# A hybrid decoder step: the samples' new sliding rows in two stores to scratch, and another order of loads around the first barrier

## The edit

The new keys and values of the samples go to a scratch tensor `s_new` in one store each. The sliding attention reads them from there, and two copies from scratch to the output windows are issued later, among the page loads of sample 2. Two of the sixteen pages of sample 0 are loaded behind the barrier, and the other two of the last four behind the latent stores. ScalarE copies the sample rows' query before the sliding values instead of after them, and VectorE's query waits for the values' sum (`z_whole`), which it makes itself just before. Behind the barrier, the four small constant loads are an event of their own, the samples' setup no longer comes nine events early on the queue, and the prompt's value load comes two events later.

```diff
+AHEAD_PAGES = 14
...
             store_kv(t)
-            pages(12, PAGES)
             t = Step.of(NT - 1)
             row = slice(SEQ, TOK)
             store(t, kr[0:NS, :], io["s_k_rope"], "kr_ok", "o_kr")
             store(t, cn[0:NS, Q_RANK:], io["s_kv_latent"], "cn_ok", "o_c")
+            pages(12, AHEAD_PAGES)
             store(t, dqk[0:NS, 0:HW], io["s_dq"][row, :], "dq_ok", "o_dq")
-            for b in range(DEC_B):
-                store(t, dqk[b * DEC_T:(b + 1) * DEC_T, HW:], io["s_win_k"][b, PAST - DEC_T:PAST, :], "dk_ok", "o_dk")
+            store(t, dqk[0:NS, HW:], io["s_new"][0], "dk_ok", "o_dk")
+            store(t, dv[0:NS], io["s_new"][1], "dv_ok", "o_dv")
             sp.wait_ge(S["o_k"], 16 * PT)
             sp.dma_start(early.causal, io["causal"][:, SEQ - 640:SEQ]).then_inc(early.sem["causal_in"], 16)
-            for b in range(DEC_B):
-                store(t, dv[b * DEC_T:(b + 1) * DEC_T], io["s_win_v"][b, PAST - DEC_T:PAST, :], "dv_ok", "o_dv")
             store(t, qm[0:NS], io["s_q"][row, :], "q_ok", "o_q")
-            for n in "o_c o_kr o_dq".split():
+            for n in "o_c o_kr o_dq o_dk".split():
                 sp.wait_ge(S[n], 16 * NT)
-            sp.wait_ge(S["o_dk"], 16 * (PT + DEC_B))
             sp.wait_ge(S["o_v"], 16 * PT)
...
                     low_up(t, 3)
+                    query(t)
                     sliding_value(t)
-                    query(t)
                     return
...
             def query(t):
                 dve.wait_ge(S["q_nope"], t.n + 1)
+                if samples(t):
+                    dve.wait_ge(S["z_whole"], 4)
...
-        early = self.early = [("setup",), ("load", 0, 0), ("load", 0, 1), ("load", 0, 2), ("load", 0, 3), ("pre_uk",), ("pre_qn",), ("pre_qr",), ("pre_new",),
+        early = self.early = [("setup",), ("const",), ("load", 0, 0), ("load", 0, 1), ("load", 0, 2), ("load", 0, 3), ("pre_uk",), ("pre_qn",), ("pre_qr",), ("pre_new",),
                               ("pre_lat", 0), ("pre_lat", 1), ("rows", 0)]
...
         if e[0] == "setup":
-            sp.wait_ge(self.at_start.sem["o_dv"], 16 * (PT + DEC_B))
+            sp.wait_ge(self.at_start.sem["o_dv"], 16 * NT)
...
             sp.dma_start(self.wuv, io["w_uv"]).then_inc(S["w_in"], 16)
+        elif e[0] == "const":
             for i in range(2):
                 sp.dma_start(self.fresh[i * NS:(i + 1) * NS, :], io["fresh"]).then_inc(S["const"], 16)
                 sp.dma_start(self.fold[i * NS:(i + 1) * NS, :], io["ident"][0:NS, 0:NS]).then_inc(S["const"], 16)
...
             for j in range(4 * h, 4 * h + 4):
-                if b:
+                if b or j >= AHEAD_PAGES:
                     self.at_start.load_page(sp, b, j, S[f"c_in{b % 3}{h}"], S[f"r_in{b % 2}{h}"])
+            if b == 2 and h == 0:
+                for i, n in enumerate(("s_win_k", "s_win_v")):
+                    sp.dma_start(io[n][:, PAST - DEC_T:PAST, :],
+                                 io["s_new"][i].rearrange("(b t) c -> b t c", t=DEC_T)).then_inc(io["moved"], 16)
...
 LATENT_LATER = {
-    "sync": {(1, "setup"): -9},
+    "sync": {(0, "load_v"): 2},
...
-        src, new = self.io[src][b], self.io[new][b]
+        src, new = self.io[src][b], self.io["s_new"][new][b * DEC_T:(b + 1) * DEC_T, :]
...
-                sp.dma_start(t[FAR_ROWS:FAR_ROWS + DEC_T, 0, :], new[PAST - DEC_T:PAST, :]).then_inc(self.S[fresh], 16)
+                sp.dma_start(t[FAR_ROWS:FAR_ROWS + DEC_T, 0, :], new).then_inc(self.S[fresh], 16)
```

More of the change, by code:

```diff
@@ L1867, in sync @@
                 self.ring.ready(sp, ("k_turn", 4 * (m - 2) + 3))
-            self.rows(sp, self.k[m % 2], "state_win_k", "s_win_k", m, f"k_in{m % 2}", f"k_new{m % 2}")
+            self.rows(sp, self.k[m % 2], "state_win_k", 0, m, f"k_in{m % 2}", f"k_new{m % 2}")
         elif e[0] == "load_v":
@@ L1872, in sync @@
                 sp.wait_ge(S["v_ok"], m - 1)
-            self.rows(sp, self.v[m % 2], "state_win_v", "s_win_v", m, f"v_in{m % 2}", f"v_new{m % 2}")
+            self.rows(sp, self.v[m % 2], "state_win_v", 1, m, f"v_in{m % 2}", f"v_new{m % 2}")
         elif e[0] == "ahead":
@@ L3281, in hybrid_decoder_step @@
     with ExitStack() as ctx:
-        io = {**io, "ident_sb": ctx.enter_context(nc.sbuf_tensor("ident_sb", [P, P], F32)), "moved": ctx.enter_context(nc.semaphore("moved")), "moves": 16 * 4 * MOVES}
-        for n, shape in (("s_a", (FC, P, A_COLS)), ("s_h", (NT, P, D_MODEL))):
+        io = {**io, "ident_sb": ctx.enter_context(nc.sbuf_tensor("ident_sb", [P, P], F32)), "moved": ctx.enter_context(nc.semaphore("moved")), "moves": 16 * (4 * MOVES + 2)}
+        for n, shape in (("s_a", (FC, P, A_COLS)), ("s_h", (NT, P, D_MODEL)), ("s_new", (2, NS, HW))):
             io[n] = nc.dram_tensor(f"scratch_{n}", shape, F32, kind="Internal").ap()
```

## What the kernel has to compute

```python
xn = rmsnorm(x, g_attn); z = xn @ w_in                # 1024 -> 416 + 3 * 512 columns
cq, ckv, kr, dq, dk, dv = split(z)                    # latent side | sliding side
q  = rmsnorm(cq, g_q_a) @ w_q_b                       # rope on part of q, on kr, dq and dk
# samples, latent side: cached pages of 128 rows, chosen by page_table, then the new rows
o_mla = softmax(q_lat @ concat(cache_ckv[page_table], ckv).T + ...) @ ...
# samples, sliding side: window of 2048 cached rows per sample, then the new 8
o_dil = dilated_attention(dq, concat(state_win_k, dk), concat(state_win_v, dv))
h = x + concat(o_mla, o_dil) @ w_out                  # then a gated MLP with a conv, residual, norm
# outputs among others: the window moved on by 8 rows
s_win_k = concat(state_win_k, dk)[:, -2048:]
s_win_v = concat(state_win_v, dv)[:, -2048:]
```

## Where the time went without the edit

| | before |
|---|---|
| time, median of three runs | 1721.24 us (1719.73 to 1721.5) |
| span of the profiled execution | 1725.7 us |
| TensorE busy | 1625.7 us (94%) |
| VectorE / ScalarE / GpSimd busy | 1128.5 (65%) / 779.4 (45%) / 887.1 us (51%) |
| mean granted TensorE clock | 0.965 of full speed |
| 16 DMA engines, share in use by the hardware queue | 54.1% |

### Its profile

One profiled execution on the slowest core, in us unless ns is written; L12 is line 12 of the kernel. 1 busy time (PEld: TensorE's weight loads), 2 busy tenths in 40 slices (PEclk: granted clock), 3 DMA queues, 4 the chain that ended last, 5 costly groups with the idle time before them and its releaser, 6 DMA issues. The chain is left out here.

```text
span 1725.7 us, 29397 instructions
## 1 busy us (share of the span) xinstructions
PE 1625.7 (94%) x10253; PEld 1461.3 (85%) x10253; DVE 1128.5 (65%) x1953; ACT 779.4 (45%) x1628; POOL 887.1 (51%) x781
## 2 busy tenths in 40 slices
PE   7999978999998799999989979999999999999997
PEld 6778867888887688888878779999999999888876
DVE  6533334767775667676643686775777776799886
ACT  5312214666676566666532243333333333433354
POOL 1000002656565278776830387776777775344464
PEclk9999995999999899999999989999999999999999
DMA  8366645232320856655576526566666665965532
GB/s 270 125 185 236 215 133 141 52 102 59 93 65 24 202 170 183 171 161 149 168 233 179 189 65 200 184 175 193 197 190 195 192 191 162 371 236 170 176 119 92
DMA packets 218160, 285.10 MB, mean 165 GB/s; under 512 B 36009, under 2 KB 140586, under 8 KB 212860
## 3 DMA queue, kind: packets, MB, share of 16 engines
q1 hardware_dynamic: 218018, 283.27, 54.1%
HBM read 235.66 MB, written 114.41 MB: 203 GB/s over the span
## 5 line engine op out<-in xcount | busy, mean ns | idle before, releaser
L2481 POOL TENSOR_TENSOR lead<-acc,lead 128x512 fp32r<-128x512 f32 x110 | 147.2, 1347 | 107.4 <-ACT lead L2613 107.4
L1112 POOL TENSOR_SCALAR a_pr<-a_pr,a_rden 128x256 f32<-128x256 f32 (+7 forms) x128 | 94.4, 749 | 197.7 <-DVE a_rden L1212 193.0
L817 PE MATMUL zp<-win_h,xT_h 128*128 128x512 f32 (+1 forms) x288 | 113.0, 393 | 3.3 <-DVE acc L668 3.3
L817 PE MATMUL zp<-win_l,xT_h 128*128 128x512 f32 (+1 forms) x288 | 111.8, 388 | 0.0
L2613 ACT CAST lead<-acc 128x512 fp32r<-128x512 f32 x105 | 64.9, 620 | 101.0 <-PE z_ps L3139 61.0
L1153 ACT ACTIVATE a_pr<-a_pr,a_nm 128x256 f32<-128x256 f32 (+7 forms) x128 | 98.6, 772 | 22.0 <-DVE a_nm L1206 21.3
L2671 ACT CAST lead<-d_ring 128x512 fp32r<-128x512 f32 x73 | 45.4, 622 | 127.8 <-PE r_ps L3231 26.9
L1286 PE MATMUL a_o<-a_ph,a_vh 128*128 128x256 f32 x288 | 88.3, 307 | 12.6 <-DVE a_pl L1216 12.5
L817 PE MATMUL zp<-win_h,xT_l 128*128 128x512 f32 (+1 forms) x256 | 99.6, 389 | 0.0
L2552 POOL TENSOR_TENSOR u_op<-d_w,u_op 128x512 fp32r<-128x512 f32 x39 | 54.7, 1406 | 78.0 <-ACT u_op L2683 78.0
L2481 POOL TENSOR_TENSOR u_op<-acc,u_op 128x512 fp32r<-128x512 f32 x44 | 80.5, 1832 | 8.9 <-DVE o_tl L2829 8.9
(11 more groups left out here) (438 smaller groups left out, 5435.1 us busy)
## 6 DMA issues: line engine op xcount, KB each, us to landing
out_s_win_k<-in_state_win_k SPq DMA_DIRECT2D x40, 816.0 KB
out_s_win_v<-in_state_win_v SPq DMA_DIRECT2D x40, 816.0 KB
d_ring<-scratch_s_a SPq DMA_DIRECT2D x106, 256.0 KB, 3.1
acc<-in_state_win_k SPq DMA_DIRECT2D x16, 768.0 KB, 6.1
acc<-in_state_win_v SPq DMA_DIRECT2D x16, 768.0 KB, 5.7
scratch_s_a<-u_us SPq DMA_DIRECT2D x22, 544.0 KB, 5.9
acc<-in_w_gate SPq DMA_DIRECT2D x23, 512.0 KB, 9.0
acc<-in_w_up SPq DMA_DIRECT2D x22, 512.0 KB, 11.3
```

The lines of the kernel that those rows point to most:

```text
L817: last = nc.tensor.matmul(z[:, 0:n], a, b, start=(k == 0 and i == 0), stop=(k == KC - 1 and i == len(terms) - 1))
L1112: nc.gpsimd.tensor_scalar(p, p, self.rden[:, k % 2, h:h + 1], 1.0, ALU.mult, ALU.mult)\
L2481: nc.gpsimd.tensor_tensor(op[n][:, 1, :], src, op[n][:, 0, :].bitcast(F32), ALU.subtract).then_inc(S["lo"], 1)
```

## Expected

The prediction took TensorE at the first block's end to be bound by the one queue issuing stores; about 7.3 us of idle time plus perhaps half a microsecond gave 1721.24 - 7.7 = 1713.5 us, range 1704 to 1717 us.

## Timing with the edit

The edit saved 0.56% of the run time.

The changed kernel takes 1713.26 us (median of five runs, 1709.39 to 1714.84) against 1721.24 us before; the ratio is 0.9944, with a 95% interval of 0.9923 to 0.9965. That is 0.24 us beside the 1713.5 us forecast, and inside the range. The interval of the ratio stands for a gain of 6 to 13 us, so that the gain is of the forecast size, while the hit to a quarter of a microsecond is luck.

A forecast was written before the change was run, and what follows sets the result against it.

The forecast's parts named there:

- What bounds the barrier: End of the first block: the one queue issuing stores binds TensorE, which starts 0.70 us after the last issue ends.
- What sets the end after the change: End of the first block: the query sets it, 251.55 + 0.49 for its store + 0.70 = 252.7 us.
- The size of the term: TensorE's idle time at the first barrier: about 7.3 us goes, all of it on the path.
- half a microsecond more for the earlier query: End of the first block: the query starts earlier, which perhaps removes another half a microsecond of idle time.
- That the order behind the barrier is worth nothing: Behind the barrier: prompt's second half comes sooner, sample setup a little later; counted as nothing.
- The two copies to the output: Copies to the output, claimed to be off the path.
- The clock: At the barrier: about 4 us of remaining idle time will probably still let the clock fall.
- some ten microseconds on its holding: Behind the barrier: if the clock stays up, half-speed work shrinks, worth perhaps ten microseconds more.
- The way to a slower kernel: Behind the barrier: reordered loads make TensorE patchier, clock returns some 22 us of work later, costing 11 us; near 1725 us.

## Review

### Why the prediction was right

The main cause of the 8.0 us gained: the one queue that issues loads and stores got through the end of the first block sooner. The last store of that block went out 2.25 us behind TensorE's last product there instead of 10.08 us, the barrier came sooner by as much, and TensorE idled 3.43 us at it instead of 11.27 us. Those 7.84 us are the gain, within what the times can tell (6 to 13 us).

- **What bounds the barrier** was named rightly. TensorE starts the second block 0.69 to 0.71 us after the query's store has been issued, in all eight profiles, whether it idles 11.27 us before that start or, with products of no use put in, only 0.90 us. Before, that store went out 7.31 us after the query was ready; in the changed kernel it goes out 0.26 us after.
- **What sets the end after the change** was forecast as the query, and is so only nearly. In the changed kernel the queue waits 0.57 us for ScalarE's copy of the values, which the change has put behind the copy of the query, then issues the values' store and one more load, and is done 0.22 us after the query is ready. The forecast had no term for this wait. It cost at most 0.26 us, as the query would have held the store otherwise.
- **The size of the term** held. Forecast were 7.3 us and perhaps half a microsecond more for the earlier query; 7.84 us were measured. That the time came within 0.24 us of the forecast is luck, as the interval allows a gain of 6 to 13 us. The sixteen stores took 6.21 us to issue and the two take 1.04 us, and the two pages would have kept the queue for about 1.6 us each; these 8.4 us less the new wait of 0.57 us come to the same, as an estimate. The query is done 1.99 us behind the last query product, where it was 2.77 us: at the old distance it would have been ready half a microsecond after the store now goes out. With sixteen stores to scratch put back alone, TensorE idled 7.05 us and the kernel took 1715.73 us. With the two stores alone in the kernel before, it idled 7.91 us and the kernel took 1716.68 us, 4.4 us less than the 1721.06 us measured beside it. So the merged stores are worth 3.4 to 3.6 us of the idle stretch by themselves, a little under half of it. With all pages loaded ahead of the barrier it idled 5.87 us; the pages had to move as well for the short stretch, although the time of that kernel, 1713.53 us, does not show it. The Trainium skill says in "DMA: Bandwidth & Descriptors", under "Issuing engines are not separate DMA queues", that the time on the sequencer for issuing a DMA is usually small beside the DMA itself. That holds here for one store (0.45 to 0.59 us of issue and 2.3 us to landing for the merged ones), but the sixteen in a row came to 6.21 us on the path to the barrier.
- **That the order behind the barrier is worth nothing** was counted rightly, though something did happen there. The samples' queries, asked for behind 1280 KB of the prompt's loads, made TensorE wait 2.66 us, and with the old order put back it waited 4.02 us for the prompt's loads instead; that kernel took 1710.68 us, a ratio of 0.9939 to before against 0.9944 for the changed one. Of these two orders each had a wait, for another load. The two copies to the output were off the path, as forecast: they were issued at about 312 us, and no engine waited for them.
- **The clock** fell in the short stretch as it did in the long one, which had been called probable. It has no part in what the two profiles differ by at this barrier: up to its return it stood at 1.2 GHz for 39 us behind TensorE's start before and for 40 us after the change. The forecast put some ten microseconds on its holding. With TensorE kept busy up to the barrier the clock stayed at 2.4 GHz through it, but fell to 1.2 GHz some 5 us later, behind a wait of 1.97 us for VectorE and about 1 us of products, and the kernel took 1713.24 us. So holding the clock through the barrier alone gave nothing that can be measured; what it is worth if it holds on was not seen. The Trainium skill says in "TensorE: Matmul & The Clock Gate", under "What's actually happening", that "the default state is throttled, and activity releases the throttle". The runs agree with the first half: in that kernel the granted clock was 0.50 from 256 to 260 us, in which TensorE did nothing. With the second half they agree only late: in the changed kernel TensorE was busy for 18.0 of the 18.4 us from 260.5 to 278.9 us, and the granted clock stayed at 0.50.
- **The way to a slower kernel**, a clock that comes back 22 us of work later, did not come. In the changed kernel's profile it came back 40 us behind TensorE's start, before 39 us. Over all eight profiles it came back for good 34 to 41 us behind the start. With all pages ahead of the barrier and with the old order of the loads it had also been up for three to four microseconds twice on the way, and the piece of the program up to the sliding block was 3.5 and 6.1 us shorter than in the changed kernel. So reordered loads and the clock can go together, and a difference of some microseconds between such kernels may be the clock's return. Whether that return belongs to a kernel or to one execution of it stays open. Each kernel has one profile, and the mean clock differs from execution to execution of one kernel: it goes from 0.970 (the profiled one) to 0.976 over five of the changed kernel, and over 26 of the kernel before from 0.969, with the longest time of 1729.2 us, to 0.978, with the shortest of 1713.68 us.

Two things stay open beside that: how much of the time the two pages moved behind the barrier save, since the idle stretch says 2.44 us and the measured time 0.3 us; and why the kernel before becomes 8.0 us slower when its idle stretch is filled with products that nothing waits for, as its barrier then comes only 0.7 us later (11.97 instead of 11.27 us behind the last query product).

### What to carry to other kernels

Where a block ends on a queue that issues its stores in order, add up the issue times ahead of the last store, and compare when that store goes out with when its data was ready; the difference is what merging stores or moving loads behind the barrier can give, as long as the data itself comes no sooner. Move things until the producers of the last data set the end, then stop: here a copy on ScalarE and the query came level within 0.3 us, and reordering the loads behind the barrier only passed a wait from one reader to another. Of two variants that differ by a few microseconds, look at when the clock came back in each before the difference is put down to the edit.

### What the runs showed of the hardware

- From the end of the last issue to TensorE's first product behind the barrier it was 0.69 to 0.71 us in eight profiles.
- A load of 192 KB took 7.1 us to land behind loads of 384, 384, 512 and 256 KB issued within 3.5 us ahead of it; in the kernel before, behind the one of 256 KB alone, it took 3.1 us.
- Stores of 8 rows in a row took 0.36 to 0.41 us of issue each to the output windows and 0.35 us to scratch, one of 64 rows 0.45 to 0.59 us.
- An idle stretch of 3.43 us at the barrier let the granted clock fall from 1.00 to 0.50, as one of 11.27 us did. With the stretch filled the clock still fell, about 5 us behind the barrier.
- Nearly the same work got the clock back for good between 34 and 41 us behind the barrier. In three of eight profiles it had been up within 4 us of TensorE's start and fallen again, in two of these once more about 28 us behind it (0.88, 0.57, 1.00 in three windows of 4 us).
- TensorE was busy for 18.0 of 18.4 us at a granted clock of 0.50 throughout (260.5 to 278.9 us of the changed kernel).
